# Halo rows as four column tiles, positions as one row, and a reordered first stage in an eight-core encoder block

## Chip, cores and metric

The program runs on all 8 cores of one Trainium2 chip, each with its own input. The metric is device time in microseconds (us) of the slowest core; lower is better.

## What is computed

One layer of an encoder block on x of 4 x 2048 x 2048, with two kinds of attention, a short convolution and a gated feed-forward part. Cut to what matters:

```python
h = rmsnorm(x, g_attn_pre)
q_sb, k_sb, v_sb, c_q, c_kv, k_rope = split(h @ w_in)      # 1024 | 1024 | 1024 | 512 | 256 | 64
o_sb  = stick_breaking_attention(q_sb, k_sb, v_sb)         # 8 heads x 128, strictly causal
q  = rmsnorm(c_q, g_cq) @ w_uq                             # per head 128 plain + 64 rotary
kv = rmsnorm(c_kv, g_ckv) @ w_ukv                          # per head 128 key + 128 value
o_mla = mla_attention(q_nope, rope(q_rope), k_nope, rope(k_rope), v)   # cos and sin of positions * inv_freq
x = x + rmsnorm(concat(rmsnorm(o_sb), rmsnorm(o_mla)) @ w_o, g_attn_post)
u = causal_depthwise_conv(rmsnorm(x, g_ffn_pre) @ w_up)    # width 3 along the sequence
x = x + rmsnorm((gelu(u_gate) * u_val) @ w_down, g_ffn_post)
```

## The kernel before

Two cores share one sequence of 2048 rows; each computes keys and values of the whole sequence and the output of its own 8 blocks of 128 rows. The convolution needs the two rows ahead of each block, so 16 halo rows are carried beside them; a slot holds two blocks with their halos, 260 columns. Each engine has a program of its own, written out by hand; semaphores order them and an engine takes its instructions strictly in order. Two parts of the program matter here.

**The first stage** (functions `a_sp`, `a_pool`, `a_pe`, `a_act`, `a_dve`). x comes transposed in 32 pieces of 512 KB, `xa`, from SP's queue into 11 buffers. Four pieces are a group g of 256 positions, and there are 8 groups. ScalarE squares each piece (`square`), TensorE sums the squares with a matrix of ones (`ones`, `group`), ScalarE makes the reciprocal root (`rsqrt`: Ln, then Exp), and VectorE writes the normalized bf16 `xT` (`norm`, 16 instructions for a group; `s_nrm` counts its quarters, each a quarter of the contraction). Two groups make a chunk n of 512 positions. For a chunk TensorE computes the key-value latent (`ckv(n, 0)` and `ckv(n, 1)`, weights `wckv`), the rotary key (`wkr`), the sum of squares of the latent, and three units of the first attention head (`first`: one K, two V units). `latent_square` and an Ln and Exp on ScalarE and two instructions on VectorE turn the latent into `ckvnT`. VectorE multiplies the rotary key by the table `CS` into `krt`, and TensorE adds its pairs with `pairsum`. `select` gathers the core's own rows of `xT` into `xO`. After the four chunks come four rounds (slot s) of the query latent from `wcq` (`cq`), each followed by its sum of squares and by the `first` units that are left.

The rotary table comes from the positions: POOL's queue copies 1024 positions to all 128 partitions (`tmpi`), VectorE takes nine instructions of 1024 columns for each half (`table`), and ScalarE takes the sine. Weights are cast from fp32 to bf16 by the transfers on POOL's queue. `wckv` is issued when the fifth piece of x is there, then the second half of the positions, `wkr`, `wk`, and `wv` after the eighth quarter is normalized. `wcq` lies where x's buffers were, so that its transfer of 2 MB waits for the last norm.

**The output projection** (functions `d_pe`, `d_act`, `d_dve`) runs after a barrier of all engines. Tile i = 0 is the 16 halo rows (`oH`), tiles 1 to 8 are the own blocks. For each of four column quarters n, eight matmuls with each of the two attention outputs fill two PSUM banks (`project`); ScalarE scales one (`scaled`), VectorE adds the other (`summed`, semaphore `s_y`), and when a tile's four quarters are there its norm, residual and second norm follow (`y_stat`, `y_norm`, `residual`, `x_stat`, `x_norm`) before TensorE turns it for the next stage. `y_norm(0)` waits for the two broadcast rows `gpost_b` and `gffn_b`. The reciprocal roots of the halo rows come from squares packed in `sqhH` and `sqmH`, 16 columns.

## Time and profile before

| what | value |
|---|---|
| median of 3 runs | 1877.19 us (1876.93 to 2213.39) |
| the profiled execution | 1876.05 us, span 1874.7 us on core 4 |
| TensorE busy | 1788.6 us (95% of the span) |
| VectorE, ScalarE, POOL busy | 804.1, 730.0, 106.8 us |
| spans of the eight cores | 1868.8 to 1874.7 us |
| granted TensorE clock, mean by core | 0.985 to 0.993 |

The span runs from the first to the last instruction of the slowest core; the rest of the profiled execution's time, 1.35 us, lies around it. Times of rows are counted from the span's start. Busy time of TensorE is a sum over instructions whose ends overlap the next one's start.

### The profile page before, as it was taken

Reading aid. Unit: us, or ns where it says so; the run is one execution under the profiler, and the core shown is the slowest. Engines: PE = TensorE matmul, PEld = TensorE weight load, DVE = VectorE, ACT = ScalarE, POOL = GpSimd, SP = SyncE. Lnnn points to the kernel's source line nnn. Section 1 sums busy time; section 2 is a strip of 40 time slices with the busy share of each in tenths; the row PEclk is TensorE's granted clock in tenths of the full one; section 3 lists DMA queues with packets and bytes.
Section 4 is the critical chain, followed back from the end, with each engine's and each line's share of the span. In section 5 each row is a group of like instructions: output and inputs, shape, how many; then the busy total and the mean of one; then the engine's idle time right before and its main releaser. Section 6 shows DMA issues by size and latency. Waiting matters only on the chain.

```text
span 1874.7 us, 36850 instructions; the slowest of 8 cores (1868.8 to 1874.7 us)
## 1 busy us (share of the span) xinstructions
PE 1788.6 (95%) x13664; PEld 1292.4 (69%) x13752; DVE 804.1 (43%) x1134; ACT 730.0 (39%) x1241; POOL 106.8 (6%) x203
## 2 busy tenths in 40 slices
PE   3899999999998999899989999999999999999998
PEld 1457777777764888644578888888888885444443
DVE  5763344444446554346644444444444442101033
ACT  3532566666686666546632222222222221101021
POOL 0000000000000000000000000000000001000000
PEclk8999999999999999999999999999999999999999
DMA  9732202021122830044534434434433456744467
GB/s 232 221 61 43 35 14 45 13 46 24 24 32 34 127 58 11 27 135 135 141 85 84 74 69 80 79 69 75 84 69 69 86 94 114 133 79 79 75 151 201
DMA packets 42139, 155.11 MB, mean 83 GB/s; under 512 B 4704, under 2 KB 6112, under 8 KB 39520
## 3 DMA queue, kind: packets, MB, share of 16 engines
q0 software_dynamic: 30128, 106.44, 33.0%
q1 hardware_dynamic: 11840, 46.31, 8.0%
q8 instruction: 117, 1.92, 0.4%
q14 instruction: 54, 0.44, 0.1%
HBM read 232.95 MB, written 16.78 MB: 133 GB/s over the span
## 4 chain that ended last, share of the span: by engine, by line
PE 89%; DMA 3%; DVE 3%; ACT 2%; issue 2%; SPq 0%; ACTq 0%; DVEq 0%; POOL 0%; POOLq 0%
PE psA L1457 16%; PE psB L1457 16%; PE psA L1606 6%; PE psB L1606 6%; PE psB L750 5%; PE psB L755 4%; PE psB L752 3%; PE psA L1243 2%; PE psA L1245 2%; PE psA L1617 2%; PE psB L1617 2%; PE psA L1085 2%; PE psB L1063 2%; PE psA L1086 2%; PE psB L1070 2%
## 5 line engine op out<-in xcount | busy, mean ns | idle before, releaser
L1457 PE MATMUL psA<-h2T,wu 128*128 128x260 bf16 x2752 | 312.0, 274 | 0.7 <-DVE Y L1495 0.7
L1457 PE MATMUL psB<-h2T,wu 128*128 128x260 bf16 x2752 | 312.0, 274 | 0.0
L1457 PEld LDWEIGHTS psA<-h2T,wu 128*128 128x128 bf16 x2752 | 268.7, 98 | 37.1 <-issue 1.0
L1457 PEld LDWEIGHTS psB<-h2T,wu 128*128 128x128 bf16 x2752 | 268.8, 98 | 36.2
L925 DVE TENSOR_TENSOR Am<-EZ,EC 128x520 bf16<-128x520 f32 (+1 forms) x160 | 107.8, 674 | 195.7 <-ACT EC L887 194.6
L1468 ACT ACTIVATE A<-psB,gp_s 128x1040 f32<-128x1040 f32 x44 | 53.6, 1217 | 255.0 <-PE psB L1457 252.7
L1487 DVE SCALAR_TENSOR_TENSOR A<-psB,gp_s,A 128x1032 f32<-128x1032 f32 x44 | 56.9, 1293 | 187.6 <-ACT A L1468 187.6
L1468 ACT ACTIVATE A<-psA,gp_s 128x1040 f32<-128x1040 f32 x44 | 53.6, 1217 | 214.8 <-PE psA L1457 211.2
L887 ACT ACTIVATE EC<-psA 128x520 f32<-128x520 f32 (+1 forms) x160 | 92.8, 580 | 86.7 <-PE psA L830 86.2
L1606 PE MATMUL psB<-wdp,G 128*128 128x512 bf16 x517 | 118.4, 379 | 0.6
L1606 PE MATMUL psA<-wdp,G 128*128 128x512 bf16 x517 | 118.3, 379 | 0.6
L1487 DVE SCALAR_TENSOR_TENSOR A<-psA,gp_s,A 128x1032 f32<-128x1032 f32 x44 | 56.9, 1293 | 138.3 <-ACT A L1468 138.3
L1118 ACT ACTIVATE Pm<-psA 128x520 bf16<-128x520 f32 (+1 forms) x160 | 89.1, 557 | 65.4 <-PE psA L1086 42.9
L750 PE MATMUL psB<-xT,wk 128*128 128x512 bf16 x426 | 110.5, 378 | 1.2 <-issue 0.2
L872 ACT ACTIVATE EZ<-psA 128x520 f32<-128x520 f32 (+1 forms) x160 | 92.9, 581 | 39.5 <-PE psA L811 18.8
L1625 ACT ACTIVATE junkF<-psA 128x512 bf16<-128x512 f32 x16 | 9.6, 597 | 239.0 <-PE psA L1606 207.8
L755 PE MATMUL psB<-wv,xT 128*128 128x256 bf16 x768 | 99.4, 272 | 0.0
L894 ACT ACTIVATE SP<-EZ 128x520 bf16<-128x520 f32 (+1 forms) x160 | 97.1, 607 | 0.1
L1637 DVE TENSOR_TENSOR y<-psA,gfp_b 128x512 f32<-128x512 f32 x12 | 8.3, 692 | 205.3 <-ACT junkF L1625 205.3
L1606 PEld LDWEIGHTS psB<-wdp,G 128*128 128x128 bf16 x528 | 51.7, 98 | 62.3
L1606 PEld LDWEIGHTS psA<-wdp,G 128*128 128x128 bf16 x528 | 51.6, 98 | 62.1
L1204 POOL DMA_DIRECT2D wu<-wup_p x88 | 46.5, 534 | 751.7 <-PE psB L1457 526.0
(247 smaller groups left out, 2718.3 us busy)
## 6 DMA issues: line engine op xcount, KB each, us to landing
wu<-wup_p POOLq DMA_DIRECT2D x88, 512.0 KB, 8.3
wdp<-wdn_p POOLq DMA_DIRECT2D x44, 512.0 KB, 6.0
xa<-x_p SPq DMA_DIRECT2D x32, 512.0 KB, 12.1
wo<-w_o POOLq DMA_DIRECT2D x4, 2048.0 KB, 18.0
xr<-x_own SPq DMA_DIRECT2D x8, 1024.0 KB, 8.2
x1s<-yv SPq DMA_DIRECT2D x8, 1024.0 KB, 5.8
out<-y SPq DMA_DIRECT2D x16, 384.0 KB, 6.1
wk<-wk_p POOLq DMA_DIRECT2D x8, 512.0 KB, 5.5
```

The source lines that it names most:

```text
L750: r = mm(PS(b, 0, 512), wk[:, i, :], xT[:, i, n * 512:(n + 1) * 512], start=(i == 0), stop=(i == 15))
L755: r = mm(PS(b, 256 * (i // 16), 256 * (i // 16) + 256), xT[:, k, t * 128:(t + 1) * 128], wv[:, k, :], start=(k == 0), stop=(k == 15))
L872: act.activation(EZ[t % 3][:, :, lo:CH], psA[:, 0:2, lo:CH], AF.Exp).then_inc(s_ez, 1)
L887: act.activation(EC[:, :, lo:CH], psA[:, 2:4, lo:CH], AF.Exp).then_inc(s_ec, 1)
L894: act.activation(SPt[t % 2][:, :, lo:CH], EZ[t % 3][:, :, lo:CH], AF.Ln, bias=1.0).then_inc(s_spl, 1)
L925: dve.tensor_tensor(Am[i % 2][:, :, lo:CH], EZ[i % 3][:, :, lo:CH], EC[:, :, lo:CH], ALU.mult).then_inc(s_am, 1)
L1118: act.activation(Pm[t % 3][:, :, lo:CH], psA[:, b:b + 2, lo:CH], AF.Exp, scale=SC_ML).then_inc(s_p, 1)
L1457: r = mm(PS(4 * hh + s, 0, CH), wu[i][hh][:, k, :], h2T[:, k, s, 0:CH], start=(k == 0), stop=(k == 15))
L1468: act.activation(A0[hh][:], PST(4 * hh)[:, :, 0:CH], AF.Identity, scale=gp[:, CW2 + col:CW2 + col + 1], bias=gp[:, CB + col:CB + col + 1]) ...
L1487: dve.scalar_tensor_tensor(A1[hh][:], U[:, :, 1:CH - 1], gp[:, CW1 + col:CW1 + col + 1], A0[hh][:, :, 2:CH], ALU.mult, ALU.add).then_inc(s ...
L1606: r = mm(PS(tb, 0, 512), G[:, c, tb * 128:(tb + 1) * 128], wdp[cc][:, q, :], start=(c == 0), stop=(c == NCT - 1))
L1617: r = mm(PS(tb, 0, 512), G[:, c, tb * 128:(tb + 1) * 128], wdp[c // 4][:, c % 4, :], start=(c == 0), stop=(c == NCT - 1))
```

## The change

- The positions come as one row of 8 KB on one partition (`posi`). VectorE makes them fp32 (`posf`), and TensorE spreads them over the partitions by a product with a row of ones (`positions`). The table is computed in place in `CS` and cut in three: `angles` and `turns(0)` ahead of the first norm, `reduced(0)` behind the second, `turns(1)` ahead of the third and `reduced(1)` behind the fourth.
- `gp`, `cbf` and `wckv` are issued first on POOL's queue; SP starts with x and waits for `wckv` ahead of the ninth piece.
- `ckv(n)` goes through both latent tiles by quarters of the contraction and waits for each quarter's norm alone. The sums of the next group stand behind both tiles. In chunk 0 the V units are put between the sums of the groups.
- ScalarE's order follows; the two sines move behind `square(2, [0, 1])` and `rsqrt(5)`.
- `wcq` comes in four transfers. In each of the four rounds the first `first` unit is cut in two halves (`halves`: eight of the 16 steps of a K or Q unit, one of the two position blocks of a V unit) that stand ahead of and behind the sum of squares.
- The halo tile of the output projection puts the four column quarters n into four strips of 32 PSUM partitions of the same bank, and its 64 matmuls change the strip with each instruction. `sqhH` and `sqmH` hold the 16 columns four times, in 128 columns, so that each strip has its scales.

```diff
-    tmpi = nc.alloc_sbuf_tensor_at("tmpi", [128, 1024], I32, offset=AR.live["vv0"][0])
-    tang = nc.alloc_sbuf_tensor_at("tang", [128, 1024], F32, offset=AR.live["vv0"][0] + 4096)
-    tflg = nc.alloc_sbuf_tensor_at("tflg", [128, 1024], F32, offset=AR.live["kT0"][0])
+    posi = nc.alloc_sbuf_tensor_at("posi", [1, S], I32, offset=AR.live["xO"][0])
+    posf = nc.alloc_sbuf_tensor_at("posf", [1, S], F32, offset=AR.live["xO"][0] + 8448)
+    tmpi = nc.alloc_sbuf_tensor_at("tmpi", [128, 1024], I32, offset=AR.live["xO"][0])
+    tflg = nc.alloc_sbuf_tensor_at("tflg", [128, 1024], F32, offset=AR.live["xO"][0] + 4096)
...
+    oner = nc.alloc_sbuf_tensor_at("oner", [1, 128], F32, offset=AR.live["krt"][0])
...
-    sp.dma_start(out=gp[:], in_=gp_d.ap()).then_inc(s_gp, 16)
-    sp.dma_start(out=cbf[:], in_=cbf_d.ap()).then_inc(s_cbf, 16)
...
         for p in range(8):
             load(p)
-            if p == 3:
-                sp.dma_start(out=sel[:], in_=sel_d.ap()).then_inc(s_const, 16)
-                sp.dma_start(out=pairsum[:], in_=psum_d.ap()).then_inc(s_const, 16)
-        for p in range(8, 32):
+        sp.wait_ge(s_wckv, 16)
+        load(8)
+        sp.dma_start(out=sel[:], in_=sel_d.ap()).then_inc(s_const, 16)
+        sp.dma_start(out=pairsum[:], in_=psum_d.ap()).then_inc(s_const, 16)
+        for p in range(9, 32):
             load(p)
...
     def a_pool():
-        def positions(i):
-            pool.dma_start(out=tmpi[:], in_=bass.AP(pos_ctx, i * 1024, [[0, 128], [1, 1024]])).then_inc(s_pos, 16)
-
-        positions(0)
+        pool.memset(oner[:], 1.0).then_inc(s_cset, 1)
+        pool.dma_start(out=posi[:], in_=pos_ctx.ap()).then_inc(s_pos, 16)
+        pool.dma_start(out=gp[:], in_=gp_d.ap()).then_inc(s_gp, 16)
+        pool.dma_start(out=cbf[:], in_=cbf_d.ap()).then_inc(s_cbf, 16)
+        pool.dma_start(out=wckv[:], in_=wckv_d.ap(), max_dma_last_dim=8192).then_inc(s_wckv, 16)
         pool.wait_ge(s_xa[4], 16)
-        pool.dma_start(out=wckv[:], in_=wckv_d.ap(), max_dma_last_dim=8192).then_inc(s_wckv, 16)
-        pool.wait_ge(s_tab, 1)
-        positions(1)
         pool.dma_start(out=wkr[:], in_=wkr_d.ap(), max_dma_last_dim=8192).then_inc(s_wkr, 16)
         pool.dma_start(out=wk[:], in_=wk_d.ap()[0], max_dma_last_dim=8192).then_inc(s_wk, 16)
-        pool.wait_ge(s_nrm, 8)
+        pool.wait_ge(s_nrm, 5)
         pool.dma_start(out=wv[:], in_=wv_d.ap()[0], max_dma_last_dim=8192).then_inc(s_wv, 16)
         pool.wait_ge(s_nrm, 32)
         pool.wait_ge(s_one, 32)
-        pool.dma_start(out=wcq[:], in_=wcq_d.ap(), max_dma_last_dim=8192).then_inc(s_wcq, 16)
+        for j in range(4):
+            pool.dma_start(out=wcq[:, j, :, :], in_=wcq_d.ap()[j], max_dma_last_dim=8192).then_inc(s_wcq[j], 16)
         pool.dma_start(out=wq[:], in_=wq_d.ap()[0], max_dma_last_dim=8192).then_inc(s_wq, 16)
...
-        def ckv(n, j):
...
+        def ckv(n):
             pe.wait_ge(s_wckv, 16)
-            pe.wait_ge(s_nrm, 8 * n + 8)
             if n > 0:
-                pe.wait_ge(s_ckn, 2 * (n - 1) + j + 1)
-            for k in range(16):
-                r = mm(PS(2 + j, 0, 512), wckv[:, k, j * 128:(j + 1) * 128], xT[:, k, n * 512:(n + 1) * 512], start=(k == 0), stop=(k == 15))
-            r.then_inc(s_ck, 1)
+                pe.wait_ge(s_ckn, 2 * n)
+            for q in range(4):
+                pe.wait_ge(s_nrm, 8 * n + 5 + q)
+                for j in range(2):
+                    for k in range(4 * q, 4 * q + 4):
+                        r = mm(PS(2 + j, 0, 512), wckv[:, k, j * 128:(j + 1) * 128], xT[:, k, n * 512:(n + 1) * 512],
+                               start=(k == 0), stop=(k == 15))
+                    if q == 3:
+                        r.then_inc(s_ck, 1)
...
+        def positions(i):
+            pe.wait_ge(s_posf, i + 1)
+            for q in range(2):
+                r = mm(PS(6 - 4 * i + q, 0, 512), oner[:], posf[:, (2 * i + q) * 512:(2 * i + q + 1) * 512], start=True, stop=True)
+            r.then_inc(s_posb, 1)
+
+        def rotary_pairs(n):
+            pe.wait_ge(s_const, 32)
+            pe.wait_ge(s_krt, n + 1)
+            mm(PS(5, 0, 512), pairsum[:], krt[:], start=True, stop=True).then_inc(s_krs, 1)
+
+        pe.wait_ge(s_cset, 5)
+        positions(0)
+        positions(1)
         pe.wait_ge(s_cbf, 16)
         group(0)
         group(1)
+        pe.wait_ge(s_ds, 2)
         for n in range(4):
             g = 2 * n + 2
-            ckv(n, 0)
+            ckv(n)
             if n > 0:
                 group(g)
-            ckv(n, 1)
             pe.wait_ge(s_wkr, 16)
             if n > 0:
                 pe.wait_ge(s_krd, n)
...
                 first(3 * n)
             if n == 0:
                 group(g)
-            pe.wait_ge(s_const, 32)
-            pe.wait_ge(s_krt, n + 1)
-            mm(PS(5, 0, 512), pairsum[:], krt[:], start=True, stop=True).then_inc(s_krs, 1)
-            if n == 0:
+                first(1)
+                rotary_pairs(0)
                 group(g + 1)
-            if n < 3:
-                first(3 * n + 1)
-                first(3 * n + 2)
+                first(2)
+            else:
+                rotary_pairs(n)
+                if n < 3:
+                    first(3 * n + 1)
+                    first(3 * n + 2)
         u = 9
-        pe.wait_ge(s_wcq, 16)
...
         for s in range(4):
             for j in range(4):
                 if s > 0:
                     pe.wait_ge(s_cqn, 4 * (s - 1) + j + 1)
+                else:
+                    pe.wait_ge(s_wcq[j], 16)
                 for k in range(16):
-                    r = mm(PS(j, 0, CH), wcq[:, k, j * 128:(j + 1) * 128], xO[:, s, k, 0:CH], start=(k == 0), stop=(k == 15))
+                    r = mm(PS(j, 0, CH), wcq[:, j, k, :], xO[:, s, k, 0:CH], start=(k == 0), stop=(k == 15))
                 r.then_inc(s_cq, 1)
+            first(u, (0,))
...
             for j in range(4):
                 r = mm(PS(4, 0, CH), cbf[:, ONES, :], sqk[:, j, 0:CH], start=(j == 0), stop=(j == 3))
             r.then_inc(s_cql, 1)
-            for _ in F0_CQ[s]:
+            first(u, (1,))
+            u += 1
+            for _ in F0_CQ[s][1:]:
                 first(u)
                 u += 1
...
+        latent_square(0, 0)
+        latent_square(0, 1)
+        square(2, [0, 1])
+        sine(0)
+        latent_rsqrt(0)
+        first(0)
+        square(2, [2, 3])
+        rsqrt(2)
+        first(1)
+        rotary_out(0)
+        square(3)
+        rsqrt(3)
+        first(2)
+        for n in range(1, 4):
+            g = 2 * n + 2
+            square(g)
+            latent_square(n, 0)
+            latent_square(n, 1)
+            rsqrt(g)
+            square(g + 1)
+            rsqrt(g + 1)
+            if n == 1:
+                sine(1)
+            latent_rsqrt(n)
...
+        def angles(i):
+            dve.wait_ge(s_posb, i + 1)
+            src = psB if i == 0 else psA
+            done(dve.tensor_scalar(CS[:, i * 1024:(i + 1) * 1024].rearrange("p (a b) -> p a b", b=512), src[:, 2:4, :],
+                                   gp[:, INVF:INVF + 1], gp[:, PHS:PHS + 1], ALU.mult, ALU.add))
+
+        def turns(i):
+            tang = CS[:, i * 1024:(i + 1) * 1024]
+            done(dve.tensor_scalar(tflg[:], tang, 1.0 / (2 * PI), None, ALU.mult))
             done(dve.tensor_copy(tmpi[:], tflg[:]))
             dve.tensor_copy(tflg[:], tmpi[:]).then_inc(s_tab, 1)
...
-            done(dve.scalar_tensor_tensor(tang[:], tflg[:], -2 * PI, tang[:], ALU.mult, ALU.add))
-            done(dve.tensor_single_scalar(tflg[:], tang[:], PI, ALU.is_gt))
...
+        def reduced(i):
+            tang = CS[:, i * 1024:(i + 1) * 1024]
+            done(dve.scalar_tensor_tensor(tang, tflg[:], -2 * PI, tang, ALU.mult, ALU.add))
+            done(dve.tensor_single_scalar(tflg[:], tang, PI, ALU.is_gt))
+            done(dve.scalar_tensor_tensor(tang, tflg[:], -2 * PI, tang, ALU.mult, ALU.add))
+            done(dve.tensor_single_scalar(tflg[:], tang, -PI, ALU.is_lt))
+            dve.scalar_tensor_tensor(tang, tflg[:], 2 * PI, tang, ALU.mult, ALU.add).then_inc(s_tab, 1)
...
+        dve.wait_ge(s_pos, 16)
+        for i in range(2):
+            dve.tensor_copy(posf[:, i * 1024:(i + 1) * 1024], posi[:, i * 1024:(i + 1) * 1024]).then_inc(s_posf, 1)
+        dve.wait_ge(s_posf, 2)
         dve.wait_ge(s_gp, 16)
-        table(0)
+        angles(0)
+        angles(1)
+        turns(0)
         norm(0)
         norm(1)
-        table(1)
+        reduced(0)
         dve.wait_ge(s_const, 32)
         for n in range(4):
...
+                turns(1)
                 norm(g)
                 norm(g + 1)
+                reduced(1)
+                dve.wait_ge(s_tab, 4)
                 select(0)
...
+        def project_halo():
+            for g in range(2):
+                for f in range(8):
+                    for n in range(4):
+                        r = mm(PS(g, 0, 512, 32 * n, 32 * n + 16), oH[:, g, f, :], wo[:, 8 * g + f, n * 512:(n + 1) * 512],
+                               start=(f == 0), stop=(f == 7))
+            r.then_inc(s_om2, 4)
+
         def project(i):
             tb, m = ORDER[i], rows(i)
             for n in range(4):
                 g = 4 * i + n
                 b = 2 * (g % 3)
-                if g >= 3:
+                if g >= 6:
...
+        def scaled_halo():
+            act.wait_ge(s_om2, 4)
+            for n in range(4):
+                q0, q1 = 32 * n, 32 * n + 16
+                act.activation(tp[0][q0:q1, :], PS(0, 0, 512, q0, q1), AF.Identity, scale=rso[q0:q1, 0, 8:9]).then_inc(s_tp, 1)
+
         def scaled(i, n):
             tb, m = ORDER[i], rows(i)
             g = 4 * i + n
             act.wait_ge(s_om2, g + 1)
-            if g >= 2:
-                act.wait_ge(s_y, g - 1)
...
+        def summed_halo():
+            for n in range(4):
+                q0, q1 = 32 * n, 32 * n + 16
+                dve.wait_ge(s_tp, n + 1)
+                dve.scalar_tensor_tensor(yv[0][0:16, n * 512:(n + 1) * 512], PS(1, 0, 512, q0, q1), rso[q0:q1, 1, 8:9],
+                                         tp[0][q0:q1, :], ALU.mult, ALU.add).then_inc(s_y, 1)
...
+    def packed_halo(tile):
+        return bass.AP(tile, 0, [[128, 128], [32, 4], [2, 8], [1, 2]])
+
+    def every_quadrant(tile):
+        return bass.AP(tile, 0, [[4 * CH, 128], [0, 4], [HC, 8], [1, 2]])
...
-                dve.tensor_copy(sqhH[:], sqh[:].rearrange("p s (e c) -> p (s e) c", c=HC)[:, :, 0:2]).then_inc(s_oqh, 1)
+                dve.wait_ge(s_cset, 6)
+                dve.tensor_copy(packed_halo(sqhH), every_quadrant(sqh)).then_inc(s_oqh, 1)
```

## Rows read from the trace of the kernel before

**Rows 1.** The page, section 4: the chain that ended last, by engine.

```profile
PE 89%; DMA 3%; DVE 3%; ACT 2%; issue 2%; SPq 0%; ACTq 0%; DVEq 0%; POOL 0%; POOLq 0%
```

**Rows 2.** Timeline, first stage, DVE and PE: start, us, instruction [idle before].

```profile
21.04 12.75 DVE L528 SCALAR_TENSOR_TENSOR xT<-xa,gp_s,rsb 128x256 bf16<-128x256 f32 x32
36.10 8.87 PE L334 MATMUL psA<-xT,wckv 128*128 128x512 bf16 x31 [10.03 <-DMA wckv<-wckv_p]
...
67.86 6.42 DVE L528 SCALAR_TENSOR_TENSOR xT<-xa,gp_s,rsb 128x256 bf16<-128x256 f32 x16 [0.31 <-ACT rsb L417]
74.78 3.40 PE L334 MATMUL psA<-xT,wckv 128*128 128x512 bf16 x15 [0.88 <-DVE xT L528]
...
141.53 8.92 PE L385 MATMUL psA<-xO,wcq 128*128 128x260 bf16 x64 [3.06 <-DMA wcq<-wcq_p]
166.57 0.60 PE L393 MATMUL psB<-sqk,cbf_s 128*128 128x260 bf16 x4 [0.74 <-ACT sqk L483]
```

**Rows 3.** Stretches: length, busy us of each engine, granted clock, DMA share, GB/s.

```profile
43.50:49.05 5.55, 4.94 (x24) 2.11 (x23) 5.07 (x5) 0.60 (x1) 0.00 (x0) 1.00 1.00 193
87.50:97.60 10.10, 10.10 (x71) 6.85 (x70) 9.44 (x24) 4.24 (x8) 0.00 (x0) 1.00 0.59 204
100.38:125.99 25.61, 25.51 (x162) 16.08 (x164) 18.48 (x42) 14.02 (x20) 2.17 (x2) 1.00 0.08 18
123.05:129.35 6.30, 6.25 (x43) 4.11 (x42) 6.16 (x5) 0.69 (x2) 1.60 (x2) 1.00 0.84 137
125.99:141.53 15.54, 11.84 (x51) 5.03 (x51) 8.06 (x12) 3.70 (x6) 0.00 (x0) 1.00 1.02 153
141.53:195.69 54.16, 50.25 (x415) 41.14 (x417) 17.13 (x22) 13.12 (x31) 1.44 (x3) 0.97 0.20 33
792.00:795.00 3.00, 3.00 (x9) 0.94 (x8) 0.00 (x0) 0.00 (x0) 0.35 (x1) 0.50 0.62 208
```

**Rows 4.** DMA queues, 18 to 24 us, then 24 to 36 us: packets, MB, share.

```profile
q1 hardware_dynamic: 561, 2.05, 99.3%
...
q0 software_dynamic: 340, 1.33, 63.4%
q1 hardware_dynamic: 415, 1.50, 39.8%
```

**Rows 5.** DMA issues around 2, 20 and 791 us: size, us to landing.

```profile
tmpi<-pos_ctx POOLq DMA_DIRECT2D x1, 512.0 KB, 10.5
...
wckv<-wckv_p POOLq DMA_DIRECT2D x1, 1024.0 KB, 15.7
...
gffn_b<-grow SPq DMA_DIRECT2D x1, 1024.0 KB, 15.0
```

**Rows 6.** Groups of ScalarE in the first stage: busy, mean ns | idle before.

```profile
L407 ACT ACTIVATE sq<-xa 128x1024 bf16<-128x1024 f32 x32 | 31.4, 1047 | 0.9 <-DMA xa<-x_p 0.9
L415 ACT ACTIVATE rsb<-psA,eps_t 128x256 f32<-128x256 f32 x8 | 3.8, 473 | 8.5 <-PE psA L304 8.5
L421 ACT ACT_TABLE_LOAD x1 | 1.3, 1283 | 0.0
```

**Rows 7.** Chain of waits, first 180 us: start, us, what.

```profile
122.48 18.60 DMA wcq<-wcq_p
```

**Rows 8.** Timeline of the output projection.

```profile
791.59 3.57 PE L1243 MATMUL psA<-wo,oH 128*16 128x512 bf16 x8 [1.22 <-DVE oH L1363]
808.64 1.67 PE L1243 MATMUL psA<-wo,oT_sb 128*128 128x512 bf16 x7 [0.16 <-issue]
813.03 2.34 DVE L1382 SCALAR_TENSOR_TENSOR yv<-yv,rsA,gpost_b 16x2048 f32<-16x2048 f32 x1 [2.88 <-ACT rsA L1322]
...
823.45 1.39 DVE L1376 SCALAR_TENSOR_TENSOR yv<-psA,rso,tp 128x512 f32<-128x512 f32 x2
825.97 1.90 PE L1243 MATMUL psA<-wo,oT_sb 128*128 128x512 bf16 x8
```

**Rows 9.** Halo matmuls of the output projection, by tile: ns min/median/max.

```profile
L1243 PE MATMUL psA<-wo,oH x24: 379/379/631, 791.6 to 806.4; 128*16 128x512 bf16 x24
```

More of the change, by code:

```diff
@@ L305, in ones, with first @@
             r.then_inc(s_one, 1)
[L307 removed]
+        def first(u, halves=(0, 1)):
             kind, n = F0[u]
[L309 to L317 removed]
+            for half in halves:
+                if u >= 2 and half == 0:
+                    pe.wait_ge(s_f0e, u - 1)
+                if kind == "K":
+                    pe.wait_ge(s_wk, 16)
+                    for k in range(8 * half, 8 * half + 8):
+                        r = mm(PS(6 + u % 2, 0, 512), wk[:, k, :], xT[:, k, n * 512:(n + 1) * 512], start=(k == 0), stop=(k == 15))
+                elif kind == "V":
+                    pe.wait_ge(s_wv, 16)
@@ L326, in first @@
-            r.then_inc(s_f0, 1)
-        def ckv(n, j):
+                else:
+                    pe.wait_ge(s_wq, 16)
+                    pe.wait_ge(s_sel, n + 1)
+                    for k in range(8 * half, 8 * half + 8):
+                        r = mm(PS(6 + u % 2, 0, CH), wq[:, k, :], xO[:, n, k, 0:CH], start=(k == 0), stop=(k == 15))
+            if 1 in halves:
+                r.then_inc(s_f0, 1)
+        def ckv(n):
             pe.wait_ge(s_wckv, 16)
-            pe.wait_ge(s_nrm, 8 * n + 8)
@@ L399, in a_act, with square @@
     def a_act():
-        def square(g):
+        def square(g, quarters=range(4)):
             if g >= 8:
                 return
-            for p in range(4 * g, 4 * g + 4):
+            for p in [4 * g + q for q in quarters]:
                 act.wait_ge(s_xa[p % NXA], 16 * (p // NXA + 1))
@@ L441, in a_act, with latent_rsqrt @@
         rsqrt(1)
[L442 to L455 removed]
+        def latent_rsqrt(n):
             act.wait_ge(s_ckl, n + 1)
@@ L1263, in d_pe @@
         pe.wait_ge(s_wo, 64)
-        for i in range(9):
+        project_halo()
+        for i in range(1, 9):
             project(i)
```

125 lines of the change are left out of this document (43 added, 82 removed).

## The prediction, made before the change was run

> **What bounds the kernel now.** I read the page's chain of waits by engine first: 89% of the span is TensorE [rows 1]. So a change pays only where TensorE stands still or does work that can go. The change touches two such places, the first 196 us and the start of the output projection; the long stages between and behind them keep their instructions, and I shift them whole.
>
> In the first stage the timeline shows two regimes. Up to 74.78 us TensorE waits: the first latent product starts at 36.10 behind 10.03 us of waiting for `wckv`, though the first norms had begun at 21.04 [rows 2]. From there it is bound by TensorE itself: from `ckv(2)` to `ckv(3)` it is busy 25.51 of 25.61 us, VectorE only 18.48 [rows 3]. Two kinds of waits are left: 3.06 us for `wcq` before the first query round, and 0.74 us in each round before the sum of squares [rows 2]. In the first 60 us the DMA engines are the scarce thing: x alone fills them and brings 2.05 MB in 6 us, 0.34 MB/us; beside a casting transfer x gets 1.50 MB and the weights 1.33 MB in 12 us, 0.125 and 0.11 MB/us [rows 4].
>
> **First stage, up to the third chunk.** I follow the new orders by hand with durations of the old rows.
>
> *Start.* Gone are two transfers of 512 KB that spread the positions; the first took 10.5 us beside x [rows 5]. x starts 0.9 us earlier, since `gp` and `cbf` leave SP's queue. `wckv` takes the place: issued at about 4 us behind three small transfers, it needs some 9 us at 0.11 MB/us [rows 4] and lands between 13 and 20 (15.7 us from issue now [rows 5]); it is wanted at 25.7. SP's queue now waits for it ahead of x8, with `sel`, `pairsum` and all later pieces behind the wait: nothing, as the eight pieces queued before it keep the engines busy till 20. x3 then lands at about 14; a square of 1.05 us, the sums, Ln of 0.47 and Exp [rows 6], 3.6 us with the gaps, give norm(0) at 17.6 instead of 21.04 [rows 2]. Bounds: no earlier than now (21.0), or 15 if `wckv` starts late. `gp` and `cbf`, now on POOL's queue ahead of `wckv`, are needed by about 13; the slowest transfer of that queue's start took 10.5 us from issue [rows 5], which is just inside, so I put them at nothing, at most 2 us. Ahead of norm(0), VectorE has the positions, two `angles` and `turns(0)`, seven instructions of 0.7 to 1.2 us against nine in the old table, from about 5 us on: hidden, unless the row of positions lands after 9.
>
> *Chunk 0.* norm(0) and norm(1) take 6.42 us each [rows 2]: done at 24.0 and 30.5. `ckv(0)` starts with the first quarter of norm(1) at 25.7, its first matmuls at half clock as now, and ends 4 us behind the last quarter, 34.5, where it was 44.97 (36.10 + 8.87). It no longer waits for a transfer. Rotary key and K unit follow at 3.6 us for 16 matmuls each (3.40 for 15 [rows 2]), the latent's sums at 0.8: 42.4. ScalarE meanwhile squares the latent, takes x8 and x9, then the sine. Sine and back cost 1.28 us of table load each [rows 6], and where the old order needed one such pair for both halves, the new one needs two pairs, 2.6 us more. It reaches x10 and x11 at 43.2. Both have landed by 40: `wckv`, `wkr`, `wk` and `wv`, 3 MB, take 27 us in which x gets 3.4 MB, and the other 2.9 MB of twelve pieces 8.5 us alone. With Ln and Exp (0.47 + 0.42) norm(2) starts at 47.5. Group 3 now stands behind a V unit and the pair product on TensorE and two copies on ScalarE: norm(3) starts at 57.6, where it was 67.86 [rows 2]. **10.3 us ahead.**
>
> *Chunk 1.* Here I expect the change to pay back a part. VectorE has behind norm(3), in order: `reduced(1)` 5.55, `select(0)` 6.30, norm(4) 6.42, and then key, table selection, norm(5) and the latent's two instructions, 10.10 for the same work now [rows 2, 3]. With norm(3) that is 34.8 us; I take 34.4, since the last stretch holds some idle (9.44 of 10.10 busy). `ckv(2)` waits for the last of them: 92.0. TensorE alone would be ready at about 86.5, so it stands some 5.5 us, most of it ahead of `rotary_pairs(1)`. `ckv(2)` started at 100.38 [rows 3]: **8.4 us ahead.** The wait for the second table ahead of `select(0)` lies in this chain and ends with it; the second sine waits on ScalarE with the latent's Ln behind it, ahead of need.
>
> *Chunk 2.* The sums of group 6 stand behind both tiles of `ckv(2)`, no more between them, so norm(6) and norm(7) begin 3.5 us later against TensorE; VectorE's part then ends where TensorE's does: 26.3 us instead of 25.61 [rows 3]: **0.7 us lost.**
>
> *Chunk 3 and the query rounds.* From `ckv(3)` to the first query matmul lie 15.54 us, 3.06 of them the wait for `wcq` [rows 2, 3]. The whole 2 MB took 18.60 us [rows 7], its first quarter alone needs some 5 to 7, and the norm that lets it go now ends 14 us ahead of the first query matmul. The wait goes and nothing is late behind it: 12.2, **3.3 us won.** In the query rounds, 54.16 us at a granted clock of 0.97 [rows 3], the first round of 64 matmuls ran 8.92 us behind the idle [rows 2], against 6.9 us for 64 x 260 columns at 2.4 GHz; without the idle I take 1.7 us of that as saved. The wait of 0.74 us [rows 2] is covered by half a unit in three rounds. In round 2 the only unit is a Q: half of it delays the sum, and the next round then waits longer for the norm, so nothing is gained there. 2.1 us: **3.8 together.**
>
> Sum of the first stage: 8.4 - 0.7 + 3.3 + 3.8 = **14.8 us**.
>
> **Output projection.** The 64 halo matmuls run from 791.59 to 808.64, 17.05 us, the first eight in 3.57 us (0.43 each, granted clock 0.50, which is 1.2 GHz), later ones at 0.22 [rows 3, 8]. No row of this kernel shows matmuls of different column strips in flight together, so the price has three rows as bounds: 16 rounds of four at 0.43, that is 6.8 us, if four overlap fully; 17.05 if they don't; and 64 x 0.631 = 40.4 us if each waits until the one before has left the array (the longest halo matmul from start to end [rows 9]). The four write four strips of their own with weights of 16 columns each and carry no wait between them; I take the first, at the pace of the first eight: 6.8. **10.2 us ahead.** If the granted clock stays at 0.50 into tile 1, its first 16 matmuls cost 0.21 us more each, 3.4 us. The Trainium skill, "TensorE: Matmul & The Clock Gate", Part 3, gives a measured speedup of 2.38 for three column tiles of M = 32 and N = 512. By that figure my estimate would be 17.05 / 2.38 = 7.2 us, a sum 0.4 us worse; no row here shows it.
>
> Not all of it stays. `y_norm(0)` started 4.4 us after TensorE went to tile 1 (813.03 - 808.64), and the bank for the tile after it came free (first `summed` of the pair at 823.45, end about 824.2) 1.8 us before TensorE wanted it at 825.97 [rows 8]. Now ScalarE gets all four halo quarters at once, and `y_norm(0)` needs four scalings, a sum and 2.88 us of statistics [rows 8]: 805 us. It also waits for `gffn_b`, issued at 791.2 and landing 15.0 us later [rows 5], at 806.2. Against a TensorE that goes to tile 1 at 798.4 that is 7.9 us, 3.5 later than now, of which 1.8 are slack: **1.7 us given back, 8.5 us won.** Queued behind this wait on VectorE is `summed(1, 0)`, which frees a bank for the next quarter of tile 1.
>
> The packing of `sqhH` in 128 columns, the two memsets and the merged semaphore cost at most a tenth of a us a head, beside other work: nothing.
>
> **Total.** 14.8 + 8.5 = 23.3 us. The profiled execution took 1876.05 us, 1.1 below the median of 1877.19. 1877.19 - 23.3 = 1853.9, **1854**.
>
> **Rivals.**
> *The strips don't overlap.* Then the halo costs its 17.05 us and the output projection wins nothing: 1877.2 - 14.8 = **1862.4**. For it: no row shows an overlap. Against: separate strips of PSUM and of the array. Chance 0.14.
> *DMA is late in chunk 0.* If `wkr` and `wk`, issued with the fifth piece of x, share the engines with x6 and x7, x7 lands near 26 instead of 20, norm(1) starts at 29.3 and all of chunks 0 and 1 shifts by 5.2: **1859**. For it: the share of 0.125 MB/us [rows 4]. Against: `wckv` took 15.7 us to land where its bytes need 9 [rows 5]; some 6 us ahead of the first bytes let x7 pass. Chance 0.12.
> *Slower: the strips drain.* If a change of strip waits for the array to empty, the halo takes 64 x 0.631 = 40.4 us [rows 9], 23.3 more than now, against 14.8 won: **1886**. It decides from 0.50 us for each matmul on (17.05 + 14.8 over 64). The Trainium skill, "TensorEngine Tiling (Array Packing)", section "Key Properties", says that a change of the tiling mode drains TensorE and a change of the tile does not; by that rule this rival pays one drain and not 64. Chance 0.05.
> *VectorE does not bind chunk 1.* If the 5.5 us of standing don't come (the key's product ahead of the norm by luck of arrival) the time is **1848**. Chance 0.06.
>
> **How the numbers follow.** The forecast has 0.63, with its own range of 1849 to 1859. The range of 8 in 10 takes in the bounds: norm(0) no earlier than now (3.4 us) with strips that don't overlap gives 1866; no standing in chunk 1 and the full 10.2 gives 1847 (1854 - 5.5 - 1.7). I give 1846 to 1867. Faster by over 2% needs 37.5 us, more than every case gives: 0.02. Slower by over 2% needs the draining strips and a first stage that loses as well: 0.02. Within 2%, which is about what a measurement of this kernel can tell from no change: 0.96.
>
> **What the changed profile would show.** norm(0) near 17.6 and `ckv(0)` with no DMA as its releaser; norm(3) near 57.6; a wait of TensorE on VectorE ahead of `rotary_pairs(1)`, some 4 us, and `ckv(2)` at 92; no wait for `wcq`, the first query round at 131; the first attention stage begins near 181 (195.69 before). In the output projection 64 halo matmuls within 7 us, and `y_norm(0)` released by `gffn_b`. The prediction is wrong if the strips run one by one, if x7 lands after 24, or if a wait that I don't see (a table load, POOL's queue) holds norm(2) beyond 50.

## The result, and the profile after

The changed kernel takes 1862.7 us (median) against 1877.06 for the kernel before measured beside it: ratio 0.9919 [0.9904, 0.9935], within 2%. 1854 was forecast, with a range of 1846 to 1867; the time lies inside, but 14.4 us were won and not 23.3. In some executions one die runs slower by itself; the ratios here leave those out, the medians of the time don't. The profiled execution took 1862.15 us, its span on the slowest core (core 1) is 1861.1.

The page's chain by engine, after:

```profile
PE 84%; DVE 5%; ACT 5%; issue 4%; DMA 2%; DVEq 0%; SPq 0%; ACTq 0%
```

TensorE fell from 89% to 84% [rows 1], VectorE rose from 3 to 5 and ScalarE from 2 to 5. Most of that lies in the output projection: from 780 to 940 us the chain spent some 131 us on TensorE before and 6 after, where VectorE has 46 and ScalarE 54. So the chain moved to these two there, and what the halo's gain is worth has to be read from them.

Cores differ by some us, so I read the same starts from the timeline of each of the eight cores and took medians (us; the kernels below the line are the experiments):

| kernel | attention stage begins | first halo matmul | halo matmuls to tile 1 | first halo matmul to first norm of y | from there to the first full feed-forward product | rest of the span |
|---|---|---|---|---|---|---|
| before | 194.64 | 789.48 | 16.36 | 20.91 | 139.76 | 922.61 |
| after | 189.05 | 782.99 | 5.00 | 13.91 | 140.05 | 922.09 |
| after_again | 188.86 | 783.10 | 5.15 | 12.97 | 140.05 | 922.20 |
| halo_alone | 191.85 | 786.67 | 5.14 | 13.15 | 140.68 | 922.47 |
| first_alone | 187.72 | 783.60 | 16.44 | 20.96 | 140.09 | 922.41 |
| strip | 188.47 | 782.86 | 9.45 | 16.27 | 140.04 | 922.21 |
| grow | 187.67 | 781.98 | 5.12 | 11.94 | 140.22 | 922.28 |
| best_2 | 179.73 | 773.40 | 5.29 | 12.09 | 140.12 | 922.13 |

Beside the halo itself two columns moved: the first stage by 5.6 us, and the first norm by 7.0 against the first halo matmul. From that norm on every kernel takes the same time to within 1 us.

The timeline of the first stage after, ScalarE, TensorE and VectorE (start, us, instruction, idle before and its releaser); they answer to [rows 2]:

```profile
9.06 3.75 PE L352 MATMUL psB<-posf,oner 1*128 1x512 f32 x4 [9.06 <-DVE posf L603]
12.61 3.62 PE L352 MATMUL psA<-posf,oner 1*128 1x512 f32 x4
16.15 3.57 PE L307 MATMUL psA<-sq,cbf_s 128*128 128x256 bf16 x16
19.37 0.69 DVE L550 CAST tflg<-tmpi 128x1024 f32<-128x1024 int32 x1
20.90 6.42 DVE L568 SCALAR_TENSOR_TENSOR xT<-xa,gp_s,rsb 128x256 bf16<-128x256 f32 x16 [0.83 <-ACT rsb L444]
...
28.17 1.06 ACT L434 ACTIVATE sq<-xa 128x1024 bf16<-128x1024 f32 x1 [2.11 <-DMA xa<-x_p]
...
31.56 6.42 DVE L568 SCALAR_TENSOR_TENSOR xT<-xa,gp_s,rsb 128x256 bf16<-128x256 f32 x16 [4.24 <-ACT rsb L444]
33.38 8.66 PE L340 MATMUL psA<-xT,wckv 128*128 128x512 bf16 x32 [3.00 <-DVE xT L568]
...
64.05 6.42 DVE L568 SCALAR_TENSOR_TENSOR xT<-xa,gp_s,rsb 128x256 bf16<-128x256 f32 x16 [3.56 <-ACT rsb L444]
66.75 7.07 PE L340 MATMUL psA<-xT,wckv 128*128 128x512 bf16 x32
...
89.38 2.05 PE L358 MATMUL psB<-krt,pairsum_s 128*128 128x512 f32 x2 [4.26 <-DVE krt L623]
91.22 8.83 PE L322 MATMUL psB<-wv,xT 128*128 128x256 bf16 x64
96.60 1.41 DVE L629 SCALAR_TENSOR_TENSOR ckvnT<-psA,gp_s,rbk 128x512 bf16<-128x512 f32 x2
99.89 7.07 PE L340 MATMUL psA<-xT,wckv 128*128 128x512 bf16 x32
126.00 7.07 PE L340 MATMUL psA<-xT,wckv 128*128 128x512 bf16 x32
140.49 7.25 PE L409 MATMUL psA<-xO,wcq 128*128 128x260 bf16 x64 [1.79 <-DVE ckvnT L629]
...
178.31 7.25 PE L409 MATMUL psA<-xO,wcq 128*128 128x260 bf16 x64 [1.05 <-DVE cqnT L643]
```

The DMA queues from 4 to 28 us (packets, MB, share of 16 engines) and the landing of the latent's weights, against [rows 4, 5]:

```profile
q1 hardware_dynamic: 1020, 3.70, 52.4%
q0 software_dynamic: 557, 1.93, 47.7%
...
wckv<-wckv_p POOLq DMA_DIRECT2D x1, 1024.0 KB, 19.7
```

Against [rows 2, 3]: `ckv(0)` 2.7 us ahead and no DMA as its releaser, norm(3) 3.8 ahead, `ckv(2)` 0.5, `ckv(3)` nothing, the first query round 1.0. The windows (length, then busy us of PE, PEld, DVE, ACT, POOL, granted clock, DMA share, GB/s) show why the third latent product came so late: TensorE stands, and then runs at 0.50.

```profile
85.00:89.40 4.40, 0.14 (x2) 0.05 (x1) 4.40 (x13) 2.84 (x4) 0.00 (x0) 0.82 0.77 234
89.40:93.00 3.60, 3.60 (x11) 1.89 (x12) 3.50 (x11) 0.60 (x1) 0.00 (x0) 0.50 0.97 284
...
126.00:140.49 14.49, 12.05 (x54) 5.13 (x53) 9.35 (x12) 3.71 (x6) 2.79 (x4) 1.00 0.96 152
140.49:190.29 49.80, 48.02 (x417) 40.32 (x417) 18.20 (x24) 12.79 (x31) 1.42 (x3) 1.00 0.28 48
```

The query rounds take 49.80 us at a clock of 1.00 against 54.16 at 0.97 [rows 3]. The timeline of the output projection after, which answers to [rows 8]:

```profile
784.57 5.08 PE L1296 MATMUL psA<-wo,oH 128*16 128x512 bf16 x64 [1.14 <-DVE oH L1433]
789.59 1.90 PE L1308 MATMUL psA<-wo,oT_sb 128*128 128x512 bf16 x8
...
799.23 2.34 DVE L1459 SCALAR_TENSOR_TENSOR yv<-yv,rsA,gpost_b 16x2048 f32<-16x2048 f32 x1 [5.61 <-DMA gffn_b<-grow]
...
802.50 1.89 PE L1308 MATMUL psA<-wo,oT_sb 128*128 128x512 bf16 x8 [2.38 <-DVE yv L1453]
```

### The profile page after: what moved, and what is told of

It is laid out like the page before. It is cut to its first block, busy times and chain, and to the rows that moved or that the text cites. A ratio compares the mean times of both kernels' runs of the same rounds, so it can differ in the third digit from the quotient of the medians.

```text
span 1861.1 us, 37001 instructions; the slowest of 8 cores (1855.9 to 1861.1 us)
## 1 busy us (share of the span) xinstructions
PE 1786.7 (96%) x13760; PEld 1290.1 (69%) x13760; DVE 806.8 (43%) x1136; ACT 730.9 (39%) x1243; POOL 109.6 (6%) x210
## 4 chain that ended last, share of the span: by engine, by line
PE 84%; DVE 5%; ACT 5%; issue 4%; DMA 2%; DVEq 0%; SPq 0%; ACTq 0%
PE psA L1536 16%; PE psB L1536 16%; PE psB L1684 6%; PE psA L1684 6%; PE psB L804 5%; PE psB L809 4%; PE psB L806 3%; PE psB L1695 2%; PE psA L1695 2%; PE psB L1119 2%; PE psA L1141 2%; PE psB L1126 2%; PE psA L1142 2%; PE psA L884 2%; PE psA L862 2%
## 5 line engine op out<-in xcount | busy, mean ns | idle before, releaser
L804 PE MATMUL psB<-xT,wk 128*128 128x512 bf16 x448 | 116.0, 378 | 1.5 <-DVE kT L831 1.5
```

The costliest lines, as they stand in the source:

```text
L804: r = mm(PS(b, 0, 512), wk[:, i, :], xT[:, i, n * 512:(n + 1) * 512], start=(i == 0), stop=(i == 15))
```

## The experiments

**The two parts by themselves.** halo_alone is the kernel before with the halo part, first_alone the kernel before with the reordered first stage; the diff of the change, cut in two.

> The kernel before with the halo part of the change alone (four halo products in four column strips, one after the other in turn). Theory A, from the profile of the changed kernel: the 64 halo matmuls take 5.0 us instead of 17.05, that is 12.0 won, and 5.6 of it is given back because VectorE's chain starts behind the row for the second norm, 14.7 us after the first halo matmul: 6.4 us won, about 1870.7, ratio 0.9966. Theory B, the forecast's price of what is given back (1.7 us): 10.3 won, about 1866.8, ratio 0.9945.

> The kernel before with the reordered first stage alone; the output projection as before. Theory A: the first stage ends 5.4 us earlier, as the changed kernel's profile has it (attention stage at 190.3 instead of 195.7), and all of it arrives at the end: about 1871.7, ratio 0.9971. Theory B: the first stage is worth the forecast 14.8 and the profile of one core hides it: 1862.3, ratio 0.992. Theory C: early cores wait for late ones and less than 3 us of it arrive: ratio above 0.9984.

Measured: halo_alone 0.9962 [0.9948, 0.9977], that is 7.1 us of 1875.6; first_alone 0.9972 [0.9961, 0.9983], 5.3 us. Theory A of both: the parts add up to 12.4, against 14.4 for the whole, and 14.8 and 10.3 lie outside the intervals. In halo_alone the first norm starts 14.8 us behind the first halo matmul, released by the second norm's row:

```profile
788.98 5.23 PE L1249 MATMUL psA<-wo,oH 128*16 128x512 bf16 x64 [1.22 <-DVE oH L1386]
...
803.76 2.34 DVE L1412 SCALAR_TENSOR_TENSOR yv<-yv,rsA,gpost_b 16x2048 f32<-16x2048 f32 x1 [5.59 <-DMA gffn_b<-grow]
```

**What makes the halo fast.** strip changes only the order of the 64 matmuls:

```
-                for f in range(8):
-                    for n in range(4):
+                for n in range(4):
+                    for f in range(8):
                         r = mm(PS(g, 0, 512, 32 * n, 32 * n + 16), ...
```

> The changed kernel with the halo matmuls in another order: the eight matmuls of one column strip follow each other, then the next strip; the same 64 matmuls of the same shapes. Theory A: the gain is the overlap of neighbours in different strips; then this order takes them one by one as before, about 17 us instead of 5.0, and the time is about 6 us over the changed kernel, 1868. Theory B: the gain is the tile of 16 columns in its strip by itself, whatever the order: 5 us again and 1862.

Measured: 1864.5 us, 0.9941 [0.9928, 0.9953]. The halo takes 9.45 us (median), between both theories: the order matters, but matmuls of one strip in a row aren't as slow as those of the kernel before. The timeline and two windows of strip, each 1 us, the first at a granted clock of 0.50 and the last at 1.00:

```profile
782.89 9.53 PE L1296 MATMUL psA<-wo,oH 128*16 128x512 bf16 x64 [1.14 <-DVE oH L1433]
...
799.25 2.34 DVE L1459 SCALAR_TENSOR_TENSOR yv<-yv,rsA,gpost_b 16x2048 f32<-16x2048 f32 x1 [2.88 <-ACT rsA L1393]
```

```profile
783.90:784.90 1.00, 1.00 (x5) 0.28 (x4) 0.00 (x0) 0.00 (x0) 0.00 (x0) 0.50 1.12 377
...
786.90:787.90 1.00, 1.00 (x13) 0.39 (x10) 0.00 (x0) 0.00 (x0) 0.00 (x0) 1.00 0.99 246
```

The 4.45 us more in the halo became 2.4 to 3.3 more at the first norm, since the row that it waited for had landed by then, and as much at the feed-forward.

The starts of the single matmuls say how many run side by side. The kernel before starts each of the 64 by itself, 0.43 us behind the last one at a clock of 0.50 and 0.22 at 1.00. The changed kernel starts them in 16 groups of four, at most 0.04 us apart within a group, on all eight cores. In strip, on all eight cores, the first four and the last four start alone and the 56 between them in 28 pairs: 36 steps, where the kernel before has 64 and the changed kernel 16. So overlap of neighbours is shown, four at a time in the changed kernel and two at a time in strip. The 28 pairs would fit if the last four matmuls of a strip ran beside the first four of the next, at each of the seven changes of strip; the trace doesn't name the strips, so that isn't shown.

**Who sets the end of the output projection.** grow:

```
-        sp.dma_start(out=gpost_b ...).then_inc(s_gb2, 16)
-        sp.dma_start(out=gffn_b ...).then_inc(s_gb2, 16)
         load_x(0)
+        sp.dma_start(out=gpost_b ...).then_inc(s_gb2, 16)
+        sp.dma_start(out=gffn_b ...).then_inc(s_const, 16)
...
             if i == 1:
-                dve.wait_ge(s_gb2, 32)
+                dve.wait_ge(s_gb2, 16)
             ...
+            if i == 1:
+                dve.wait_ge(s_const, 48)
             if i >= 1:
                 x_norm(i - 1)
...
     def f_dve():
-        dve.wait_ge(s_gb2, 48)
+        dve.wait_ge(s_gb2, 32)
```

> The changed kernel; in the output projection the halo rows of x are loaded ahead of the two norm rows, and the first norm waits for the first row alone (the second row is waited for ahead of the second norm). Theory A: VectorE's chain from the first norm on sets the end of the output projection. The first norm then starts about 796.4 instead of 799.2, the second at 803.7 instead of 807.5, TensorE's 3.2 us of waits in the first tiles go below 0.7, and the time falls by some 3.8 us to 1858.3. Theory B: what is given back comes from the banks and the tail of the stage on TensorE's side, whatever the first norm does: less than 1 us.

Measured: 1859.72 us, 0.9916 [0.9903, 0.9929], which by itself can't be told from the changed kernel. By the stage marks the output projection, from the first halo matmul to the first full feed-forward product, is 152.2 us long against 153.0 to 153.9 in the changed kernel: 0.8 to 1.7, less than theory A's 3.8. The first norm now waits for its own statistics alone, and TensorE's stands up to the last projection are down to some 0.6 us, from 3.2 on core 1 of the changed kernel:

```profile
795.10 2.34 DVE L1458 SCALAR_TENSOR_TENSOR yv<-yv,rsA,gpost_b 16x2048 f32<-16x2048 f32 x1 [2.88 <-ACT rsA L1392]
...
806.50 1.89 PE L1307 MATMUL psA<-wo,oT_sb 128*128 128x512 bf16 x8 [0.42 <-DVE yv L1452]
```

The mechanism of theory A holds all the same, and the last columns of the table show it: from the first norm to the feed-forward takes 139.2 to 141.0 us in the 112 core timelines of the fourteen profiles, whatever TensorE did ahead of it. Within it, from the first of the nine tiles' norms to the ninth takes 118.1 to 118.9 us. VectorE stands 41 to 42 us of that, and every one of these waits is for the reciprocal root that ScalarE makes from what VectorE has just written; none is for TensorE, which itself stands between 0 and 5.6 us there without changing the length. So the chain goes over VectorE and ScalarE alone, and what the norm starts earlier is won, no more and no less. A size was wrong: I took core 1, where the first norm waits for that row, for all cores; on four of the eight it waits for its statistics already.

**The lead lost in chunk 1.** late_table moves the second half of the table behind the norms of chunk 1 and the selection of own columns into chunk 3; late_table_2 corrects two places of it. The diff of late_table_2 to the changed kernel (late_table has `sine(1)` ahead of `square(g)` at n == 2, and `select(3)` ahead of the last loop):

```
 ScalarE, chunk loop
             rsqrt(g)
+            if n == 2:
+                sine(1)
             square(g + 1)
             rsqrt(g + 1)
-            if n == 1:
-                sine(1)
...
 VectorE
             if n == 3:
-                select(1)
+                select(0)
...
                 norm(g)
                 norm(g + 1)
+            if n == 1:
                 reduced(1)
                 dve.wait_ge(s_tab, 4)
-                select(0)
+        select(1)
         select(2)
-        select(3)
         for s in range(4):
+            if s == 1:
+                select(3)
```

> The changed kernel with VectorE's and ScalarE's order of chunks 1 to 3 changed: the second half of the table is reduced behind the norms and the latent of chunk 1, its sine stands at the head of chunk 2 on ScalarE, and the first selection of own columns moves from chunk 1 into chunk 3. Theory A: VectorE's 11.8 us of table and selection ahead of the fourth group's norm is what uses up the lead (the lead is 3.8 us at the norm of group 3 and 0.5 at the third latent product, with a wait of 4.3 us and the half clock behind it). Then the third latent product starts about 93 instead of 99.9, chunk 2 still fits (VectorE some 22 of 26 us), and the time is about 7 us lower: 1855.5. Theory B: the work only moves; VectorE binds chunk 2 or 3 instead and at most 2 us are won.

Measured: 1867.2 us, 0.9938 [0.9925, 0.9951], no better than the changed kernel; the attention stage begins at 192.3 (median). But the third latent product came at 92.85, as theory A has it, and TensorE's wait and the half clock behind it are gone. Theory B then takes it back at two places that its timeline names, ScalarE waiting for the table ahead of norm(6), and VectorE with three selections ahead of the first query chunk:

```profile
66.75 6.86 PE L340 MATMUL psA<-xT,wckv 128*128 128x512 bf16 x31
92.85 6.85 PE L340 MATMUL psA<-xT,wckv 128*128 128x512 bf16 x31
107.68 6.42 DVE L568 SCALAR_TENSOR_TENSOR xT<-xa,gp_s,rsb 128x256 bf16<-128x256 f32 x16 [9.89 <-ACT rsb L444]
123.94 6.85 PE L340 MATMUL psA<-xT,wckv 128*128 128x512 bf16 x31
...
156.67 8.92 PE L409 MATMUL psA<-xO,wcq 128*128 128x260 bf16 x64 [3.82 <-DVE cqnT L644]
```

> As late_table, but the second sine stands on ScalarE behind the norm of group 6 instead of at the head of chunk 2, and the selection of the last own columns behind the first normed query chunk instead of ahead of it. Theory A: late_table's lead of 7 us at the third latent product was lost at the two places its trace shows (group 6's norm 9.7 us idle behind ScalarE's wait for the table; 3.8 us of TensorE's wait for the first normed query chunk). Then the lead stays: third latent product at about 93, fourth at 119, first query product at 133.5, attention stage at 183.5: 6.5 us less than the changed kernel in the same call. Theory B: VectorE as a whole has too much work between the norm of group 3 and the first query chunk, and the lead goes whatever the order: within 1.5 us of the changed kernel.

> The changed kernel itself, unaltered, as the base for the two kernels beside it. Its first stage ended 5.4 us earlier than before in one execution and its output projection was 6.6 us shorter; both theories expect 12 to 15 us less than before: ratio 0.992 to 0.9935.

Measured together: the changed kernel 1862.34 us, 0.9903 [0.9858, 0.9949]; late_table_2 1858.01, 0.9881 [0.9817, 0.9944]. The intervals overlap; the marks don't: chunk 1, from the second to the third latent product, takes 26.1 us on all cores instead of 32.7 to 33.1, and the attention stage begins at 183.8 instead of 188.9 (medians). 7 us were won in chunk 1 and 2.3 to 3.7 lost in chunk 2 (28.4 to 29.8 us for 26.1). So VectorE's order in chunk 1 was the cause, and the work has room elsewhere.

**The wait behind the removed one.** cq_wait:

```
         u = 9
-        pe.wait_ge(s_ckn, 8)
...
                     pe.wait_ge(s_wcq[j], 16)
+                    if j == 2:
+                        pe.wait_ge(s_ckn, 8)
```

> The changed kernel with the wait for the last normed latent put ahead of the third quarter of the first query product instead of the first quarter; the first two write other banks. Theory A: the 1.79 us in which TensorE stands there go away, as two quarters of 1.8 us each run in them: 1860.3. Theory B: the next step, the sum of squares or the latent's sums on ScalarE, waits as much longer: less than 0.5 us.

Measured: 1861.28 us, 0.9925 [0.9898, 0.9952], which by itself tells nothing. The marks do: chunk 3 takes 12.5 us (median of the cores) instead of 14.5, the attention stage begins at 187.4 instead of 188.9 to 189.1, and nothing waits in its place:

```profile
139.71 7.26 PE L410 MATMUL psA<-xO,wcq 128*128 128x260 bf16 x64
154.19 7.26 PE L410 MATMUL psA<-xO,wcq 128*128 128x260 bf16 x64
```

**DMA in the first 30 us.** wckv_later issues the latent's weights (and the key's behind them) when the sixth piece of x has landed, wkr_later the key's two weights behind the eighth:

```
 wckv_later                                     wkr_later
+  pool.wait_ge(s_xa[5], 16)                       pool.dma_start(out=wckv ...)
   pool.dma_start(out=wckv ...)                 -  pool.wait_ge(s_xa[4], 16)
-  pool.wait_ge(s_xa[4], 16)                    +  pool.wait_ge(s_xa[7], 16)
   pool.dma_start(out=wkr ...)                     pool.dma_start(out=wkr ...)
```

> The changed kernel with the latent's weights issued when the sixth piece of x has landed, and the two further weights directly behind them. Theory A: the casting transfer of these weights beside x is why x arrives slowly (the eighth piece at 28.2 us instead of some 17). Then the eighth piece lands by 22, the norm of group 1 starts at 27.3 instead of 31.6, now bound by the norm ahead of it, and 4 us arrive at the end: 1858. Theory B: the positions' products on TensorE ahead of the first sums hold the first norms; the norm of group 1 stays at 31 and the time within 1 us of 1862. Theory C: the weights now land too late and the first latent product waits for them: 1862 to 1867.

> The changed kernel with the key's two weights issued behind the eighth piece of x instead of the fifth. Theory A (the rival on record: these two share the engines with the last two pieces): the eighth piece lands at 22 to 24, the norm of group 1 starts 4 us earlier and the time is 1858. Theory B (the latent's weights, issued at 4 us, are what shares with x): the eighth piece lands within 2 us of where it does now, at most 1.5 us won: 1860.5 to 1862.

Measured: wckv_later 1867.1 us, 0.9942 [0.9930, 0.9954], wkr_later 1864.73, 0.9931 [0.9897, 0.9965]; both no better than the changed kernel. What DMA moved, first in the changed kernel, then in wckv_later:

```profile
10.00:14.00 4.00, 4.00 (x6) 1.66 (x5) 1.08 (x1) 1.06 (x1) 0.00 (x0) 1.00 1.00 225
14.00:18.00 4.00, 4.00 (x12) 1.67 (x11) 1.83 (x3) 1.06 (x1) 0.00 (x0) 1.00 1.04 202
```

```profile
14.00:18.00 4.00, 4.00 (x8) 1.23 (x7) 1.94 (x2) 1.06 (x1) 0.00 (x0) 1.00 0.97 343
18.00:22.00 4.00, 2.76 (x13) 1.62 (x11) 2.83 (x5) 1.05 (x3) 2.25 (x3) 1.00 0.32 70
```

Without the weights beside it x alone moves at 343 GB/s, and its eighth piece lands at 19.5 us (median). With them the engines are as full and move 202 in all: from 10 to 18 us 0.84 MB of x, about 105 GB/s, and 0.87 MB of the weights' queue (`gp` and `cbf` are on it too), which takes 67.9% of the engines' time for them. Theory A of wckv_later is right as far as norm(1), which follows norm(0) without a gap, and `ckv(0)` starts at 29.65 instead of 31.3 to 31.9 (medians). But SP's queue waits for these weights ahead of the ninth piece, and the share returns there; a kernel with the later weights and without that wait was not run. Core 1 of wckv_later:

```profile
21.94 12.76 DVE L568 SCALAR_TENSOR_TENSOR xT<-xa,gp_s,rsb 128x256 bf16<-128x256 f32 x32 [0.85 <-ACT rsb L444]
30.09 9.12 PE L340 MATMUL psA<-xT,wckv 128*128 128x512 bf16 x32 [3.31 <-DVE xT L568]
46.70 1.06 ACT L434 ACTIVATE sq<-xa 128x1024 bf16<-128x1024 f32 x1 [4.91 <-DMA xa<-x_p]
57.62 6.42 DVE L568 SCALAR_TENSOR_TENSOR xT<-xa,gp_s,rsb 128x256 bf16<-128x256 f32 x16 [1.06 <-ACT rsb L444]
71.23 7.07 PE L340 MATMUL psA<-xT,wckv 128*128 128x512 bf16 x32
```

On six cores the second latent product is 2 to 7 us later than in the changed kernel, on two it is some 3 earlier. wkr_later: the eighth piece lands at 25.8 (medians; the changed kernel's at 26.6 and 25.9) and `ckv(0)` starts at 31.15 as ever, so the key's weights were not what held x. Then `wv` is late, here on core 2, and the second latent product 3 us (68.7 against 65.3 to 65.9):

```profile
53.44 6.03 PE L322 MATMUL psB<-wv,xT 128*128 128x256 bf16 x32 [2.54 <-DMA wv<-wv_p]
```

The rival on record named the right event and the wrong transfer.

**All together.** best is late_table_2, grow and cq_wait in one; best_2 has the second sine behind the squares of group 7:

```
             rsqrt(g)
-            if n == 2:
-                sine(1)
             square(g + 1)
+            if n == 2:
+                sine(1)
             rsqrt(g + 1)
```

> late_table_2 with the loads and waits of grow and with cq_wait's wait put together. Theory A: the three lie in different stretches and add: 6.5 + 2.2 + 1.6 = 10.3 us less than the changed kernel in the same call, ratio to before about 0.987. Theory B: a lead in the first stage is given back to the cores' common transfers or to the output projection's chain: at most 5 us less.

> best with the second sine one step later on ScalarE, behind the squares of group 7 instead of ahead of them. Theory A: chunk 2 takes 28.4 to 29.8 us in late_table_2 and best, where it took 26.1, because the sums of group 7 wait for squares that stand behind the sine's table load, and TensorE's clock falls after that wait. Then chunk 2 takes 26.5 to 27.5 us and the time is 2 to 3 us below best's, ratio to before about 0.984. Theory B: VectorE's second norm and latent end chunk 2 whatever the squares do, as the first reading puts the last latent at 119.0 and the fourth product at 121.4: less than 0.7 us.

Measured: best 1855.62 us, 0.9854 [0.9795, 0.9914], 6.7 us below the changed kernel measured with it: the parts add, though to less than the 10.3 of theory A, as chunk 2 lost 2.3 to 3.7 and grow's part was 0.8 to 1.7 by itself. best_2 1852.58 us, 0.9876 [0.9858, 0.9893]: chunk 2 takes 26.5 us on all cores, theory A, and the attention stage begins at 179.7 (best: 182.7). Its ratio can't be set against best's, whose interval is over three times as wide; by the medians it is 22.8 us below before, best 21.0. Core 6, the slowest, of best_2:

```profile
93.00 6.85 PE L340 MATMUL psA<-xT,wckv 128*128 128x512 bf16 x31
...
119.50 6.85 PE L340 MATMUL psA<-xT,wckv 128*128 128x512 bf16 x31 [0.51 <-DVE ckvnT L630]
...
131.82 7.26 PE L410 MATMUL psA<-xO,wcq 128*128 128x260 bf16 x64
```

## Why the prediction was right or wrong, step by step

- **Start.** norm(0) was put at 17.6 and came at 20.90, no earlier than before. The step left out a cost on TensorE: the row of positions is spread by eight fp32 matmuls of 0.9 us, 9.06 to 16.2, and the sums of group 0 stand behind them. VectorE's part was not hidden either, though the row landed at 8.1, ahead of the 9 that the step names: its two `angles` wait for these products, and `turns(0)` ends at 20.07, 0.83 us ahead of norm(0). In wckv_later, where x comes faster, norm(0) starts no earlier (21.94 on core 1). That it would start earlier without these products wasn't tried.
- **Arrival of x.** "Keep the engines busy till 20": the eighth piece came at 28.0 on the slowest core, later than in the kernel before (23.1 to 24.1 on its cores), and norm(1) started at 31.56 instead of 24.0. Of these 7.6 us 3.3 come from the start, since norm(1) follows norm(0) by at least 6.42; 4.2 are the wait ahead of norm(1), which is gone in wckv_later. Both are ahead of everything in chunks 0 and 1. The forecast had `wckv` landed between 13 and 20 and x back at its full rate; it landed at 23, 19.7 us from issue, and x moved at about 105 GB/s beside it, 343 alone. The rates that the forecast took from [rows 4] held, 0.11 MB/us for the weights' queue and 0.10 for x; the time in which both move did not. That queue brought 0.03 MB by 8 us, and `gp` and `cbf`, 0.32 MB, are ahead of `wckv` on it, which the step counts as small. The Trainium skill, "DMA: Bandwidth & Descriptors", section "Queues, rings and completion order", says that each engine takes turns between the queues that have work. The trace agrees: from 10 to 18 us, with both at work, the weights' queue moved 237 packets and x's 233.
- **Chunk 0** from there on: norm(1) to norm(3) takes 32.5 us, 33.6 forecast. The lead at norm(3) is 3.8 instead of 10.3, the late start and no more.
- **Chunk 1.** VectorE from norm(3) to the second latent's end: 34.0 us (64.05 to 98.0), 34.4 forecast, and TensorE stands ahead of `rotary_pairs(1)` for 4.26, "some 4". Left out was the clock behind it: 0.50 until 93, the pair product in 2.05 us and 64 V matmuls in 8.83, so that TensorE is the later one at 99.89, where the forecast had 92.0 from an earlier norm(3). late_table shows that all of the 7 us by which chunk 1 is longer than chunk 2 hang on this order.
- **Chunk 2**: 26.1 us, 26.3 forecast.
- **Chunk 3**: 14.49 us, 12.2 forecast. The wait for `wcq` went, but "nothing is late behind it" was wrong: 1.79 us of wait for the normed latent stood behind it, and cq_wait takes them away.
- **Query rounds**: 49.8 us, 50.4 forecast, 4.4 won, with the wait of about 1 us ahead of the last round as said.
- **Halo.** 5.0 us instead of 6.8: full overlap, 16 groups of four, and the clock rose to 1.00 inside. The rival of strips that don't overlap is out, that of strips that drain too. The Trainium skill, "TensorE: Matmul & The Clock Gate", Part 3, has 2.38 for three column tiles; four in turn gave 16.4 / 5.0 = 3.3 here.
- **What is given back.** `gffn_b` as the releaser of the first norm was right on four of the eight cores: 14.6 us behind the first halo matmul forecast, 14.66 on core 1. (The 7.9 us behind tile 1 are 7.8 by the step's own numbers.) The price was wrong: the step set the delay against a slack of 1.8 us in TensorE's banks. There is no slack, the chain from the first norm on has a length of its own, and the gain is what the norm moved: 20.9 - 13.9 = 7.0, not 8.5.
- **Sum**: first stage 14.8 forecast, 5.3 to 5.6 measured; output projection 8.5 forecast, 7.0 measured. The likeliest case, 1849 to 1859, failed: in its first two steps, in the clock that chunk 1 left out, and in the price of what is given back. The time lies in the wide range, but x7 landing after 24 was one of the prediction's own signs of being wrong. "DMA is late in chunk 0" (1859, chance 0.12) is nearest to what happened, its norm(1) at 29.3 close to the cores' 29.4 to 31.6, though it blames the key's weights. "The strips don't overlap", with 1862.4, is within 0.3 us of the measured time by coincidence: they overlapped fully.
